# Two up projections back to back at the end of each FFN, and four smaller reorderings, in a fused three-stage transformer kernel

**Trace summary.** The page is one execution under the profiler, slowest core; times in us unless marked ns, Lnnn a source line. Parts: engine busy times, 40 slices in busy tenths (PEclk is TensorE's granted clock), DMA queues, the critical chain, the costliest instruction groups (busy, mean ns, idle before and its releaser), DMA issues.

```text
span 1170.2 us, 22991 instructions
## 1 busy us (share of the span) xinstructions
PE 1149.8 (98%) x8973; PEld 1088.3 (93%) x8973; DVE 884.0 (76%) x1553; ACT 661.5 (57%) x1010; POOL 80.0 (7%) x77
## 2 busy tenths in 40 slices
PE   9999999999999999999999999999999999999997
PEld 7999788889999999999888999999998889999996
DVE  5775875577568878777787787878766878887776
ACT  6764223255556555657466665555565666656564
POOL 0064441020000000000000000000000000000000
PEclk9999989999999999999999999999999999999999
DMA  9542020255446565546332366564572324655541
GB/s 361 203 134 83 2 73 19 77 177 181 144 148 246 186 211 176 204 151 207 122 109 80 119 239 203 178 211 164 170 231 94 94 88 150 213 182 210 185 165 46
DMA packets 38403, 182.43 MB, mean 156 GB/s; under 512 B 4528, under 2 KB 4800, under 8 KB 30144
## 3 DMA queue, kind: packets, MB, share of 16 engines
q1 hardware_dynamic: 37616, 178.64, 44.8%
q0 software_dynamic: 720, 2.88, 0.8%
HBM read 180.45 MB, written 1.05 MB: 155 GB/s over the span
## 4 chain that ended last, share of the span: by engine, by line
PE 84%; DVE 9%; ACT 2%; DMA 2%; issue 1%; POOL 1%; SPq 0%; DVEq 0%; ACTq 0%
PE ps L714 23%; PE ps L715 22%; PE ps L716 22%; DVE w_lo L2143 2%; PE ps L1428 2%; DMA raw<-in_win 2%; PE ps L1454 1%; ACT w_hi L1588 1%; PE ps L1269 1%; PE ps L1441 1%; PE ps L1280 1%; PE ps L1161 1%; PE ps L1279 1%; DVE arena L2792 1%; PE ps L1003 1%
## 5 line engine op out<-in xcount | busy, mean ns | idle before, releaser
L2143 DVE TENSOR_TENSOR w_lo<-raw,w_hi 128x1024 fp32r<-128x1024 f32 (+4 forms) x232 | 365.1, 1584 | 72.9 <-ACT w_hi L1588 70.4
L714 PE MATMUL ps<-hT_hi,w_hi 128*128 128x256 f32 x1408 | 395.1, 281 | 0.3
L715 PE MATMUL ps<-hT_lo,w_hi 128*128 128x256 f32 x1408 | 390.4, 277 | 0.0
L716 PE MATMUL ps<-hT_hi,w_lo 128*128 128x256 f32 x1408 | 390.4, 277 | 0.0
L1588 ACT ACTIVATE w_hi<-raw 128x1024 fp32r<-128x1024 f32 (+4 forms) x235 | 315.7, 1352 | 88.5 <-PE ps L716 83.8
L714 PEld LDWEIGHTS ps<-hT_hi,w_hi 128*128 128x128 f32 x1408 | 265.2, 188 | 6.9 <-issue 2.4
L716 PEld LDWEIGHTS ps<-hT_hi,w_lo 128*128 128x128 f32 x1408 | 265.4, 189 | 0.0
L715 PEld LDWEIGHTS ps<-hT_lo,w_hi 128*128 128x128 f32 x1408 | 265.2, 188 | 0.0
L714 PE MATMUL ps<-w_hi,hT_hi 128*128 128x378 f32 (+2 forms) x448 | 158.9, 355 | 2.9 <-DVE w_lo L2143 2.5
L714 PE MATMUL ps<-a_hi,w_hi 128*128 128x256 f32 x560 | 155.8, 278 | 0.6 <-DVE a_lo L2280 0.6
L716 PE MATMUL ps<-a_hi,w_lo 128*128 128x256 f32 x560 | 154.7, 276 | 0.0
(11 more groups left out here) (363 smaller groups left out, 1358.4 us busy)
## 6 DMA issues: line engine op xcount, KB each, us to landing
raw<-in_ffn_b SPq DMA_DIRECT2D x63, 1024.0 KB, 5.0
raw<-in_ffn_b SPq DMA_DIRECT2D x63, 512.0 KB, 5.1
raw<-in_win SPq DMA_DIRECT2D x32, 756.0 KB, 4.4
raw<-in_win SPq DMA_DIRECT2D x18, 776.0 KB, 5.9
raw<-in_wo SPq DMA_DIRECT2D x24, 512.0 KB, 3.9
raw<-in_wk SPq DMA_DIRECT2D x8, 512.0 KB, 3.8
raw<-in_wv SPq DMA_DIRECT2D x8, 512.0 KB, 4.2
raw<-in_wout SPq DMA_DIRECT2D x8, 512.0 KB, 4.7
```

The source lines that it names most:

```text
L714: pe.matmul(out, a_hi_, b_hi, start=start, stop=False)
L715: pe.matmul(out, a_hi_, b_lo, start=False, stop=False)
L716: return pe.matmul(out, a_lo_, b_hi, start=False, stop=stop)
L2143: dve.tensor_tensor(w_lo[:, slot, lo:hi], raw[:, slot, lo:hi], w_hi[:, slot, lo:hi].bitcast(F32), ALU.subtract).then_inc(lo_done[part], 1)
```

**Old kernel.**

- time, median of 3 runs: 1170.58 us (1169.2 to 1181.87)
- the profiled execution: 1171.96 us, its span 1170.2 us
- PE busy: 1149.8 us (98%)
- DVE busy: 884.0 us (76%)
- ACT busy: 661.5 us (57%)
- POOL busy: 80.0 us (7%)
- mean granted TensorE clock: 0.993 of full speed

**Reference program.**

```python
def _rmsnorm(x, w):
    xf = x.astype(jnp.float32)
    y = xf * lax.rsqrt(jnp.mean(xf * xf, axis=-1, keepdims=True) + EPS)
    return (y * w.astype(jnp.float32)).astype(x.dtype)

# FFN, D_FF = 2816, the convolution is causal over 3 tokens (the second block adds a bias)
u = causal_dwconv(h @ w_up[l], conv_w[l], conv_b[l])
gate, up = u[..., :D_FF], u[..., D_FF:]
x = x + (jax.nn.silu(gate) * up) @ w_down[l]

# a layer of the second block opens with
h = rms_norm(x, g_attn[l])
z = h @ w_in[l]
# and the whole ends with
return rms_norm(x, g_final)
```

**Modification.**

1. **FFN end.** PE does up(20), up(21), down(18), down(19), down(20), down_last. ACT and DVE have the steps of tiles 20 and 21 written out in a new order.
2. **Layer opening.** The second part of the layer's first chunk is made low in two pieces of 756 columns, with the fourth `add_pair` ahead of them. PE waits for the first piece at k = 4 and for the second at k = 6. ACT makes its fourth `high_pair` before it splits the next chunk.
3. **Mixer opening.** At i = 1 ACT copies chunk 1 out of PSUM before it splits chunk 3.
4. **Attention.** ACT copies groups 8 and 9 before step 1's exponentials, and in step 3 it copies the turned weights before the exponentials.
5. **Last norm.** PE sums the squares into columns (128 tokens by 1) with the squares as weights, ACT and DVE work on 128x2, and PE turns the result back into a row in PSUM, from which DVE's last products read.

```diff
@@ columns, PE
-                            if early and k == KT // 2:
-                                pe.wait_ge(up_lo, 2)
-                            elif k == (3 * KT // 4 if early else KT // 2):
+                            if k == KT // 2:
+                                pe.wait_ge(up_lo, 2 + 2 * n_ffn)
+                            if k == 3 * KT // 4:
                                 chunk(c0, 1)
@@ ffn, PE
-                pairs(pe, 4, NFT, one)
-                down(NFT - 2, 1, False).then_inc(used, 2)
+                pairs(pe, 4, NFT - 2, one)
+                for i in range(NFT - 2, NFT):
+                    up(i, i % 2, 4 + i % 2)
+                for i in range(NFT - 4, NFT - 1):
+                    down(i, 1 - i % 2, False).then_inc(used, 2)
                 for half in range(2):
                     down_last(half)
@@ last norm, PE
-                ins = pe.matmul(ps[:, stat_bank(N_LAST), 0:T], bc(ones[:], P), squares_of(N_LAST)[:, i], start=i == 0, stop=i == 6)
+                for t in range(TT):
+                    ins = pe.matmul(ps[:, stat_bank(N_LAST), t:t + 1], squares_of(N_LAST)[:, i, t * P:(t + 1) * P], ones[:],
+                                    start=i == 0 and t == 0, stop=i == 6 and t == TT - 1)
             ins.then_inc(n_col, 1)
+            pe.wait_ge(n_ms, norm_no(N_LAST))
+            for t in range(TT):
+                ins = pe.matmul(ps[:, stat_bank(N_LAST) + 1, t * P:(t + 1) * P], bc(rs_of(N_LAST, t), P), ident, start=True, stop=True)
+            ins.then_inc(n_row, 1)
@@ section
                 if isinstance(i, int):
+                    if c0 == C_IN and i == 1:
+                        epilogue(i, slot)
                     if i < n - later:
                         split(c0 + i + 2, slot, chunk_size(c0 + i + 2))
+                    if c0 == C_IN and i == 1:
+                        return
@@ ffn, ACT
                 pairs(act, 6, 20, one)
-                one(20)
+                tap(20, 0)
+                if after is not None:
+                    split_part(after, 0, chunk_size(after), 0, base + 21)
+                silu(20, 0)
+                split_part(c0 + 21, 1, 3072, 1)
                 split_part(c0 + NFT, 0, 512, 1, base + 21)
                 tap(21, 1)
                 split_part(c0 + NFT + 1, 1, 512, 1, base + 22)
+                high(20, 0)
                 silu(21, 1)
                 high(21, 1)
@@ layer opening, ACT
                 split_part(b, 0, chunk_size(b), 1)
-                high_pair(k, 2)
+                for q in range(2, 4):
+                    high_pair(k, q)
                 split_part(b + 1, 1, chunk_size(b + 1), 0, (l + 1) * NFT)
-                high_pair(k, 3)
                 squares_now(k)
@@ attention step, ACT (weights(i) is the exponentials' part of step(i))
+                    if i != 3:
+                        weights(i)
                     if 2 <= i < len(LAYER) + 2:
...
+                    if i == 3:
+                        weights(i)
@@ between, ACT
                         step(0)
-                        step(1)
                         for n in (8, 9):
                             turned_group(n)
+                        step(1)
@@ last norm, ACT
-            s(act.activation(row_scale(N_LAST), ps[:, stat_bank(N_LAST), 0:T], ACT.Sqrt, bias=epsilon[:], scale=1.0 / D), n_rs)
+            s(act.activation(ms_of(N_LAST), ps[:, stat_bank(N_LAST), 0:TT], ACT.Sqrt, bias=epsilon[:], scale=1.0 / D), n_rs)
@@ ffn, DVE
                 pairs(dve, 6, 20, one)
-                one(20)
+                scaled(20, 0, 4)
+                low(19, 1)
+                conv(20, 0)
+                if after is not None:
+                    split_part(after, 0, chunk_size(after), 0)
+                act(20, 0)
+                split_part(c0 + 21, 1, 3072, 1)
+                scaled(21, 1, 5)
                 split_part(c0 + NFT, 0, 512, 1)
-                scaled(21, 1, 5)
+                conv(21, 1)
                 low(20, 0)
-                conv(21, 1)
                 act(21, 1)
+                split_part(c0 + NFT + 1, 1, 512, 1)
                 low(21, 1)
-                split_part(c0 + NFT + 1, 1, 512, 1)
@@ layer opening, DVE
                 low_pair(k, 1)
-                split_part(after, 0, chunk_size(after), 1)
+                add_pair(finished, 3)
+                dve.wait_ge(hi_done[1], second_parts(after))
+                half_, third = chunk_size(after) // 2, 3 * chunk_size(after) // 4
+                dve.tensor_tensor(w_lo[:, 0, half_:third], raw[:, 0, half_:third], w_hi[:, 0, half_:third].bitcast(F32),
+                                  ALU.subtract).then_inc(up_lo, 1)
                 low_pair(k, 2)
-                add_pair(finished, 3)
+                dve.tensor_tensor(w_lo[:, 0, third:2 * half_], raw[:, 0, third:2 * half_], w_hi[:, 0, third:2 * half_].bitcast(F32),
+                                  ALU.subtract).then_inc(lo_done[1], 1)
                 low_pair(k, 3)
@@ last norm, DVE
-            s(dve.reciprocal(row_scale(N_LAST), row_scale(N_LAST)))
-            s.fence()
-            row = bc(row_scale(N_LAST).unsqueeze(1), 2, T)
+            s(dve.reciprocal(stat[:, RS + 2 * N_LAST:RS + 2 * N_LAST + TT], ms_of(N_LAST)), n_ms)
+            dve.wait_ge(n_row, len(ROW_STAGES) + 1)
+            row = bc(ps[:, stat_bank(N_LAST) + 1, 0:T].unsqueeze(1), 2, T)
```

More of the change, by code:

```diff
@@ L906, in up @@
                                 if i:
-                                    pe.wait_ge(up_lo, n + 3)
+                                    pe.wait_ge(up_lo, 2 * n + 3)
                                 else:
@@ L1693, in one @@
                         up_part(i + (c0 + 2), slot)
-                    elif i == NFT - 2 and after is not None:
-                        split_part(after, 0, chunk_size(after), 0, base + 21)
                     silu(i, slot)
@@ L1934, in relu, with weights @@
                     s(act.activation(relus[t], dots[:, :, 0:P * (t + 1)], ACT.Relu), l_["act_relu"])
-                def step(i):
+                def weights(i):
                     if i < len(LAYER):
@@ L1944, in step @@
                         s(ins, at_exp)
+                def step(i):
+                    if i != 3:
+                        weights(i)
                     if 2 <= i < len(LAYER) + 2:
@@ L2289, in one @@
                         split_part(i + (c0 + 2), slot, 3072, 0, n)
-                    elif i == NFT - 2 and after is not None:
-                        split_part(after, 0, chunk_size(after), 0)
                     act(i, slot)
```

**Estimate beforehand.** PE, busy 98% of the span, was taken to bound the kernel, so only its gaps and the end could be won. Gains of 6.55 us against costs of 14.1 gave +7.5 on the 1170.58 median: 1178, range 1166 to 1185.

**Outcome.** Slower: a run takes 0.93% more time than it did.

The changed kernel takes 1182.99 us in the median of its runs (1176.14 to 1200.38). The kernel before, run beside it, takes 1171.28 (1166.85 to 1182.1). The ratio is 1.0093, with a 95% interval of 1.0069 to 1.0117; it leaves out the changed kernel's two longest runs (1195.51 and 1200.38), which are over 1.5% above its fastest. The time lies in the range and above its middle: 1178 was predicted. The profiled execution took 1182.32 us against 1171.96 before.

The account below looks back on a forecast made before the run.

Parts of the forecast that it names:

- FFN end, PE's and the other side: FFN ends: down(20) stalls behind a split awaiting down(18); down_last 3.7 us later, +11.1 in three; T counts from up(20)'s start.
- B: Rival: down(20) doesn't wait, as DVE or ACT gets past the split earlier; 1163 us; chance 0.1.
- The clock: FFN-end stalls: the granted clock falls, costing 1.0 us each (bounds 0 and 1.7), +3.0 us for three.
- C: Rival: clock stays low for two spells after each stall, 3.4 us per FFN, not 1.0; 1185 us; chance 0.12.
- Layer opening: Openings of both layers: PE's late starts shrink; gain 1.35 us per layer, 2.7 together (bounds 0 and 3.7).
- Mixer opening: Mixer's opening: PE no longer waits at 33.19 for chunk 1's copies; gain 1.3 us (bounds 0 and 1.3).
- Attention: Both layers' attention: PE's waits of 0.8 and 1.1 us nearly go; gain 1.7 us (bounds 0.5 and 1.9).
- D: Rival: reorderings in openings and attention give only lower bounds, another wait being behind them; 1182 us; chance 0.1.
- Last norm: Serial tail: smaller root and reciprocal outweigh PE's new row; net gain 0.85 us (bounds 0.3 and 1.3).
- Sum: Whole kernel: gains of 6.55 us against costs of 14.1, net +7.5 us, predicting 1178.

Follow-up runs that it names:

- the opening kernel: Changed kernel with the FFN end of before and also the layer openings of before: 1171.48 us, ratio 0.9982.
- the repaired kernel: Changed kernel, tile 21's scaled, tap, conv and tile 20's high, low moved ahead of the split waiting for down(18): 1165.19 us, ratio 0.9932; repeat 1172.89, 0.9988.

**Why the prediction was right.**

**FFN end, PE's and the other side.** Right step by step. In T: ACT's split at 13.86 (predicted 13.9), DVE's low part at 14.96 (15.0), scaled(21) at 16.1 (16.1), the convolution at 17.94 (17.9), low(20) done at 20.07 (20.15), down(20) at 20.12 (20.3). down_last came at 24.57 and not at 23.1, which is the clock: with PE kept busy it came at 23.05. The wait is worth 3.5 us in the sections against 3.7. The reading that `used` at 2·c0 + 40 means down(18) carried the whole forecast, and B, which doubted it, is out.

**The clock.** The mechanism holds and its size was off: 1.6 us per stop against 1.0. The length of a spell was right (3.4 us). I put its start 2.5 us into the stop, with part of it on idle time. In the changed kernel it came later: PE ended at 513.4, the clock was still 1.00 in 515 to 517 and fell 4.6 us after the end, about 1 us after work had resumed. The whole spell lay on work, which was my upper bound (1.7). The term is 4.8 and not 3.0. That start isn't fixed: over the six stops it is 2.4 to 5.2 us after the last matmul, so this size is that of one profile. C was given 0.12 and priced at 3.4 us in each FFN. What it describes came in two of the three FFNs of the kernel with the new FFN end alone, at 2.9 and 2.5 us, and in none of the changed kernel's profile. The mean granted clock of the changed kernel's other runs goes down to 0.986 from the 0.993 profiled, so it may have come there too, which no trace shows.

**Layer opening.** 2.9 us against 2.7. From the opening to the second chunk PE needs 11.19 us (535.52 - 524.33) where it needed 12.56, 1.37 less against the 1.35 predicted for a layer; the wait shown is 0.55 (predicted 0.8), the rest being the late start behind it.

**Mixer opening.** 0.8 to 1.1 against 1.3: the upper bound was taken as the value, though the row's own DMA wait showed that the split in front has no fixed time. In the changed kernel the transposes start at 32.13 and not at 31.87.

**Attention.** 2.2 against 1.7, above its bound of 1.9 by little: DVE followed, and L1441's wait went completely. With the opening's 2.9 this rules out D.

**Last norm.** 0.6 in the changed kernel, 1.1 where the clock stays up, against 0.85.

**Sum.** The terms measured give 3 · 5.05 - 5.0 - 1.1 - 0.6 = +8.5 against the +7.5 predicted. The wait came out 0.6 us under its term and the clock 1.8 over it. The two profiled executions differ by 10.4: the second rhythm in one FFN adds 6.2, and before the first FFN the changed kernel is 5.6 us shorter (349.37 against 354.99), where the reordering accounts for 1.1 and the second rhythm from 320 on in the kernel before for 0.8. As to the rest, the granted clock was low in the kernel before in 150 to 158 and in 212 to 216. The first of these windows before:

```profile
150.00:158.00 8.00, 7.13 (x35) 6.18 (x34) 5.08 (x6) 0.77 (x2) 4.40 (x4) 0.57 0.06 17
```

and both after, at full clock:

```profile
150.00:158.00 8.00, 6.99 (x53) 6.07 (x51) 5.56 (x9) 2.65 (x5) 5.26 (x6) 1.00 0.18 66
212.00:216.00 4.00, 4.00 (x32) 3.21 (x31) 1.20 (x4) 1.33 (x2) 0.00 (x0) 1.00 0.26 100
```

The kernel with the new FFN end alone bears this out: it has the old mixer opening, no low clock and no second rhythm ahead of its first FFN, and reaches it at 350.24, 4.7 us sooner than the kernel before.

The medians differ by 11.7, or 10.9 by the ratio, some 2 to 3 us more than the terms. With steps of 6 us drawn by chance in each run, that rest isn't explained and needn't be a step of the change. The lowest runs of the two, 1176.14 and 1166.85, differ by 9.3, nearer to the terms.

**Luck.** The working knew nothing of the steps of 6 us, and 8 of the changed kernel's 20 runs lie above the range's 1185. That the median lies inside it is in part luck; that the sections of the profile agree with the terms is not.

**What to carry to other kernels.**

When work is moved on one engine, look up which semaphore count each moved step gives and who waits for exactly that count: a downstream split that needs a buffer back can stand at the head of two queues and hold everything behind it. Put the steps that feed the next matmul ahead of such a wait, and the same matmul order costs nothing. When the times of one kernel come in steps, count instructions per window at full clock before explaining a median, and compare kernels by sections between the same instructions. A result that rests on one profile of one stop may change in the next: look at every stop of the kind before giving it a price.

**What the runs showed of the hardware that was not expected.**

- A matmul of 256 columns has two start-to-start times at the same granted clock of 1.00, 0.1133 and 0.1178 us. The second lasts for whole FFNs (9 of 36), lived through stops of 1.2 and 1.4 us in the kernel with the old ACT and DVE order, had ended behind the stop of 3.6 us in the changed kernel, and ended at one matmul of 64 columns (2 of 2). The first was never left while PE ran without a stop. A short wait, with 0.3 to 0.5 us from one start to the next, can turn either into the other: in the opening kernel the one ahead of down_last ended the second rhythm in FFN 0 and began it in FFN 2, and in the repaired kernel's first profile the one ahead of down(20) began it in all three FFNs. In the Trainium skill, "TensorE: Matmul & The Clock Gate" gives in its part on the 56 ns gap a warm spacing of the columns at 2.4 GHz and about 2.5 ns, which would be 109.2 ns here, an estimate by that page; both measured values are above it.
- After a stop of 3.6 us the granted clock fell 2.4 to 5.2 us after the last matmul, which was between 1.3 us before and 1.5 us after work resumed (six stops). It stayed low for 3.4 us in four cases and for 6.8 in two; beyond the wait the first cost 1.3 to 1.6 us (three cases) and the second 2.5 and 2.9. After stops of 1.3 and 1.5 us in a row it didn't fall, and matmuls into an unread bank kept it up.
- A matmul of 64 columns between ones of 256 costs 0.14 us, more than the 0.1133 of a neighbour four times its size.
